# Down projections of a two-block model: sums staged earlier, two products kept in their forerunners' PSUM banks, next weights' low halves by VectorE

**Trace summary.** The page is one execution under the profiler, slowest core; times in us unless marked ns, Lnnn a source line. Parts: engine busy times, 40 slices in busy tenths (PEclk is TensorE's granted clock), DMA queues, the critical chain, the costliest instruction groups (busy, mean ns, idle before and its releaser), DMA issues.

```text
span 1858.9 us, 23413 instructions
## 1 busy us (share of the span) xinstructions
PE 1796.6 (97%) x9552; PEld 1498.6 (81%) x9552; DVE 1159.9 (62%) x1592; ACT 804.9 (43%) x1280; POOL 677.0 (36%) x420
## 2 busy tenths in 40 slices
PE   7999988999999999999999999989999999999897
PEld 7788977888887878777788888868788898888686
DVE  5686644333348845785457666779674466666797
ACT  6664344222226643557624433355333234333462
POOL 1434533333453034211134345533301334455431
PEclk9999999999999999999999999989999999999998
DMA  5112032455647532110134555475332236555652
GB/s 204 69 57 69 8 127 102 149 204 201 214 172 262 190 119 88 69 46 24 46 114 160 194 210 182 159 256 179 114 114 91 91 141 222 181 183 196 254 177 102
DMA packets 52360, 266.69 MB, mean 143 GB/s; under 512 B 5347, under 2 KB 8459, under 8 KB 29851
## 3 DMA queue, kind: packets, MB, share of 16 engines
q1 hardware_dynamic: 52252, 265.20, 40.9%
HBM read 228.43 MB, written 38.29 MB: 143 GB/s over the span
## 4 chain that ended last, share of the span: by engine, by line
PE 80%; DMA 7%; DVE 5%; POOL 5%; ACT 2%; issue 1%; SPq 1%; ACTq 0%; DVEq 0%
PE ps L665 23%; PE ps L666 23%; PE ps L667 23%; DMA w_sums<-extra 4%; DMA extra<-in_wbig 2%; PE ps L1271 2%; POOL wL L2886 1%; DMA extra<-w_sums 1%; PE ps L1238 1%; PE ps L1234 1%; PE ps L1256 1%; POOL extra L2855 1%; PE ps L745 1%; DVE wL L2111 1%; POOL extra L2853 1%
## 5 line engine op out<-in xcount | busy, mean ns | idle before, releaser
L665 PE MATMUL ps<-hH,wH 128*128 128x512 f32 (+1 forms) x1568 | 595.8, 380 | 4.4 <-DVE rows L2540 1.5
L667 PE MATMUL ps<-hH,wL 128*128 128x512 f32 (+1 forms) x1568 | 590.7, 377 | 0.0
L666 PE MATMUL ps<-hL,wH 128*128 128x512 f32 (+1 forms) x1568 | 590.6, 377 | 0.0
L2886 POOL TENSOR_TENSOR wL<-raw,wH 128x1024 fp32r<-128x1024 f32 (+2 forms) x86 | 207.5, 2435 | 507.8 <-ACT wH L1506 500.0
L665 PEld LDWEIGHTS ps<-hH,wH 128*128 128x128 f32 x1568 | 296.0, 189 | 59.5 <-DVE rows L2540 2.0
L667 PEld LDWEIGHTS ps<-hH,wL 128*128 128x128 f32 x1568 | 295.9, 189 | 54.3
L666 PEld LDWEIGHTS ps<-hL,wH 128*128 128x128 f32 x1568 | 296.1, 189 | 51.9
L1506 ACT ACTIVATE wH<-raw 128x1024 fp32r<-128x1024 f32 (+2 forms) x226 | 223.8, 1040 | 143.6 <-PE ps L667 140.9
L2111 DVE TENSOR_TENSOR wL<-raw,wH 128x1024 fp32r<-128x1024 f32 (+1 forms) x140 | 227.0, 1661 | 47.1 <-ACT wH L1506 47.1
L2686 DVE SCALAR_TENSOR_TENSOR ft<-ps,cols,ft 128x511 f32<-128x511 f32 (+1 forms) x176 | 131.5, 747 | 157.0 <-ACT ft L1934 153.7
L1934 ACT ACTIVATE ft<-ps,cols 128x512 f32<-128x512 f32 x88 | 60.6, 689 | 190.9 <-PE ps L667 190.9
(11 more groups left out here) (406 smaller groups left out, 2952.3 us busy)
## 6 DMA issues: line engine op xcount, KB each, us to landing
raw<-in_wbig SPq DMA_DIRECT2D x115, 1024.0 KB, 5.1
extra<-in_wbig SPq DMA_DIRECT2D x42, 1024.0 KB, 4.9
w_sums<-extra SPq DMA_DIRECT2D x33, 1024.0 KB, 8.4
raw<-w_sums SPq DMA_DIRECT2D x21, 768.0 KB, 6.3
extra<-w_sums SPq DMA_DIRECT2D x15, 768.0 KB, 6.2
rows<-in_rows SPq DMA_DIRECT2D x12, 512.0 KB, 6.4
raw<-in_wbig SPq DMA_DIRECT2D x18, 256.0 KB, 4.5
x<-in_x SPq DMA_DIRECT2D x8, 512.0 KB, 5.4
```

The source lines that it names most:

```text
L665: e.matmul(o, hi, m_hi, start=first, stop=False)
L666: e.matmul(o, hi, m_lo, start=False, stop=False)
L667: return e.matmul(o, lo, m_hi, start=False, stop=end)
L2886: e.tensor_tensor(wL[r][:, cs], raw[r][:, cs], wH[r][:, cs].bitcast(F32), ALU.subtract).then_inc(*low_pool.one(c, h))
```

**Old kernel.**

| what | value |
|---|---|
| time, median of 3 runs | 1866.67 us (1863.91 to 1867.5) |
| the profiled execution | 1860.74 us, its span 1858.9 us |
| TensorE (PE) busy | 1796.6 us, 97% of the span |
| VectorE (DVE) busy | 1159.9 us, 62% |
| ScalarE (ACT) busy | 804.9 us, 43% |
| GpSimd (POOL) busy | 677.0 us, 36% |
| chain that ended last | PE 80%, DMA 7%, DVE 5%, POOL 5%, ACT 2% |
| PE idle at the start of the first down projection (530 to 600 us) | 3.0 us, one wait for `wL` by VectorE |
| the same in the second (1195 to 1245 us) | 8.5 us, two waits, the longest 6.3 |
| the same in the third (1700 to 1775 us) | 7.9 us, two waits, the longest 5.7 |
| DVE busy between 1245 and 1290 us, within the second | 42.29 us of 45 |
| mean granted TensorE clock | 0.989 |

**Reference program.**

```python
f = (jax.nn.silu(h @ ffn_w_gate[l]) * (h @ ffn_w_up[l])) @ ffn_w_down[l]   # first block
x = x + rmsnorm(f, post_ffn_norm[l])
...
def conv_ffn(x, w_up, conv_w, w_down):                                     # second block, two layers
    h = causal_dwconv_2(x @ w_up, conv_w)
    g, v = jnp.split(h, 2, axis=-1)
    return (jax.nn.silu(g) * v) @ w_down
...
    f = conv_ffn(x, ffn_w_up[layer], ffn_conv_w[layer], ffn_w_down[layer])
    x = layer_norm(ALPHA * x + f, ln_g[layer, 1], ln_b[layer, 1])
```

**Patch.** While the up products run, SyncE issues the store and the next stage ahead of the weights of the next up chunk instead of behind them, and GpSimd makes the sums of a staged chunk before it waits for that chunk's branch tile. The first stage waits for the last chunk ahead of the up stage. The rows that the norm needs are loaded after the sixth chunk of down weights (`q == 5`) instead of ahead of the third.

P2 and P3 no longer start in cleared banks: they go on accumulating in the banks of P1 and P5, so that output halves 0 of the first two token tiles need no further add from `parts_f`, and the partial sum of P5 for half 1 is no longer formed by VectorE. P4 takes the banks of P6, and the transposes take other banks. The last four chunks of P2 and P3 are done in another order. The low halves of the chunk that follows a down projection (51 and 101) are made by VectorE instead of GpSimd, and its two halves are cast and subtracted around the last steps of the norm instead of between or after them. GpSimd's adds of the residual for the first two tiles wait for later chunks (12 and 13 instead of 8 and 10), and there is one instead of two for each of these tiles.

```diff
@@ -124 +124 @@
-BY_POOL = {1} | set(range(3, 19)) | set(range(51, 69)) | {101, 102} | set(range(111, 117))
+BY_POOL = {1} | set(range(3, 19)) | set(range(52, 69)) | {102} | set(range(111, 117))
@@ -587 +587 @@
-        def ring_free(c):
+        def ring_free(c, h):
@@ -591 +591 @@
-                return dn.pe.at(n, "done", 26) if c in (51, 101) else dn.pe.at(n, "P3", 1)
+                return dn.pe.at(n, "done", 26 + h) if c in (51, 101) else dn.pe.at(n, "P3", 1)
@@ -619 +619 @@
-                return ((4, 5), (6, 7), (2, 3), (4, 5))[i][j]
+                return ((6, 7), (4, 5), (0, 1), (6, 7))[i][j]
@@ -663,0 +664,6 @@
+            def three_more(o, hi, lo, m_hi, m_lo, end):
+                e.matmul(o, hi, m_hi, start=False, stop=False, skip_group_check=True)
+                e.matmul(o, hi, m_lo, start=False, stop=False, skip_group_check=True)
+                return e.matmul(o, lo, m_hi, start=False, stop=end, skip_group_check=True)
@@ -754 +760 @@
-                banks = {"P1": (4, 5), "P5": (2, 3), "P7": (0, 1), "P6": (6, 7), "P4": (4, 5), "P2": (6, 7), "P3": (0, 1)}
+                banks = {"P1": (4, 5), "P5": (2, 3), "P7": (0, 1), "P6": (6, 7), "P4": (6, 7), "P2": (4, 5), "P3": (2, 3)}
@@ -777 +783 @@
-                    bank[banks["P5"][j]] = [dn.dve.at(n, "P5", j)]
+                    bank[banks["P5"][j]] = [dn.dve.at(n, "C22", j)]
@@ -786,0 +793,2 @@
+                    if p != "P4":
+                        return three_more(ps[banks[p][j]][:, :], hi[:, ms], lo[:, ms], w_half(wH, v)[:, ns], w_half(wL, v)[:, ns], end)
@@ -809 +817 @@
-                            m = part_b(v, p, 0, j, v == 6, False)
+                            m = part_b(v, p, 0, j, False, False)
@@ -816,10 +824,11 @@
-                    for vs in ((13, 14), (15, 16)) if j == 0 else ((14, 15), (13, 16)):
-                        for p in ("P2", "P3"):
-                            for v in vs:
-                                ready_b(v)
-                                m = part_b(v, p, 0, j, False, v == 16)
-                            if j == 1 and vs == (14, 15) and p == "P3":
-                                m.then_inc(*dn.pe.one(n, "done", 26))
-                            if v == 16:
-                                m.then_inc(*dn.pe.one(n, p, j))
-                    bank[banks["P2"][j]] = [dn.dve.at(n, "P2", j)]
+                    if j:
+                        for v in (14, 15):
+                            for p in ("P2", "P3"):
+                                m = part_b(v, p, 0, j, False, False)
+                            m.then_inc(*dn.pe.one(n, "done", 12 + v))
+                    for p in ("P2", "P3"):
+                        for v in (13, 16) if j else (13, 14, 15, 16):
+                            ready_b(v)
+                            m = part_b(v, p, 0, j, False, v == 16)
+                        m.then_inc(*dn.pe.one(n, p, j))
+                    bank[banks["P2"][j]] = [dn.dve.at(n, "P2", j)] if n else [res.act.at("f", "sq", j, 0), res.dve.at("f", "scaled", j, 0)]
@@ -1375 +1384,7 @@
-            return dn.dve.at(n, ("P2", "P3")[h] if i < 2 else ("P4", "C22")[h], i % 2)
+            if i < 2 and h == 0:
+                return dn.pe.at(n, "P2", i)
+            return dn.dve.at(n, "P3" if i < 2 else ("P4", "C22")[h], i % 2)
+        def branch_half(i, h):
+            return q4v(ps[4 + i][:, :]) if i < 2 and h == 0 else part(i, h)
@@ -1487,0 +1503,3 @@
+                if n < 2:
+                    split_done.add(DOWN[n] + 12)
+                    high_half(DOWN[n] + 12, 0)
@@ -1490 +1508 @@
-                    split(DOWN[n] + 12)
+                    high_half(DOWN[n] + 12, 1)
@@ -1501,6 +1519,9 @@
-                r = c % 2
-                for h, cs in enumerate(halves_of(c)):
-                    w.wait_ge(*landed[r].at(c))
-                    if c >= 2:
-                        w.wait_ge(*ring_free(c))
-                    e.activation(wH[r][:, cs], raw[r][:, cs], ACT.Copy).then_inc(*cast.one(c, h))
+                for h in range(2):
+                    high_half(c, h)
+            def high_half(c, h):
+                r, cs = c % 2, halves_of(c)[h]
+                w.wait_ge(*landed[r].at(c))
+                if c >= 2:
+                    w.wait_ge(*ring_free(c, h))
+                e.activation(wH[r][:, cs], raw[r][:, cs], ACT.Copy).then_inc(*cast.one(c, h))
@@ -1793 +1814 @@
-                    e.activation(junk_f, part(i, h), ACT.Square, accum_out=st[:, a:a + 1]).then_inc(*res.act.one("f", "sq", i, h))
+                    e.activation(junk_f, branch_half(i, h), ACT.Square, accum_out=st[:, a:a + 1]).then_inc(*res.act.one("f", "sq", i, h))
@@ -2062 +2082,0 @@
-                    partial("P5", j, ("P5", 2), part(j, 1), part(j, 1))
@@ -2079 +2099 @@
-                add_last(2, 0, "P4", 4)
+                add_last(2, 0, "P4", 6)
@@ -2083 +2103 @@
-                add_last(3, 0, "P4", 4)
+                add_last(3, 0, "P4", 6)
@@ -2094,2 +2114,5 @@
-                    add_last(i, 0, "P2", 6)
-                    add_last(i, 1, "P3", 0)
+                    add_last(i, 0, "P2", 4)
+                    add_last(i, 1, "P3", 2)
+                    if n < 2 and i == 0:
+                        split_done.add(DOWN[n] + 12)
+                        low_half(DOWN[n] + 12, 0)
@@ -2096,0 +2120,2 @@
+                    if n < 2 and i == 0:
+                        low_half(DOWN[n] + 12, 1)
@@ -2108,4 +2133,7 @@
-                r = c % 2
-                for h, cs in enumerate(halves_of(c)):
-                    w.wait_ge(*cast.at(c, h))
-                    e.tensor_tensor(wL[r][:, cs], raw[r][:, cs], wH[r][:, cs].bitcast(F32), ALU.subtract).then_inc(*low_dve.one(c, h))
+                for h in range(2):
+                    low_half(c, h)
+            def low_half(c, h):
+                r, cs = c % 2, halves_of(c)[h]
+                w.wait_ge(*cast.at(c, h))
+                e.tensor_tensor(wL[r][:, cs], raw[r][:, cs], wH[r][:, cs].bitcast(F32), ALU.subtract).then_inc(*low_dve.one(c, h))
@@ -2506 +2534 @@
-                w.wait_ge(*half_done(0, i, h))
+                w.wait_ge(*(res.act.at("f", "sq", i, 0) if i < 2 and h == 0 else half_done(0, i, h)))
@@ -2508 +2536 @@
-                e.tensor_tensor(whole(scaled_f, i)[:, 4 * h:4 * h + 4, :], part(i, h), q4v(rows[0][:, 512 * h:512 * h + 512]), ALU.mult).then_inc(*res.dve.one("f", "scaled", i, h))
+                e.tensor_tensor(whole(scaled_f, i)[:, 4 * h:4 * h + 4, :], branch_half(i, h), q4v(rows[0][:, 512 * h:512 * h + 512]), ALU.mult).then_inc(*res.dve.one("f", "scaled", i, h))
@@ -2512,2 +2540,3 @@
-                w.wait_ge(*(dn.dve.at(0, "C22", i - 2) if i > 1 else dn.dve.at(0, "P5", i)))
-                e.tensor_tensor(part(i, h), part(i, h), q4v(ps[bank + i % 2][:, :]), ALU.add).then_inc(*dn.dve.one(0, name, i % 2))
+                if i > 1 or h:
+                    w.wait_ge(*dn.dve.at(0, "C22", i % 2))
+                    e.tensor_tensor(part(i, h), part(i, h), q4v(ps[bank + i % 2][:, :]), ALU.add).then_inc(*dn.dve.one(0, name, i % 2))
@@ -2712 +2740,0 @@
-                    w.wait_ge(*dn.pool.at(d, "x", i, 1))
@@ -2713,0 +2742 @@
+                        w.wait_ge(*dn.pool.at(d, "x", i, 1))
@@ -2715 +2744 @@
-                    w.wait_ge(*dn.pool.at(d, "x", i, 0))
+                    w.wait_ge(*(dn.pool.at(d, "x", i, h) if i > 1 or h else ffn.act.at("x", d - 1, i)))
@@ -2833,0 +2863,2 @@
+                    if m % 2 == 0:
+                        weight_sums(n, m // 2)
@@ -2842,2 +2872,0 @@
-                    if m % 2 == 0:
-                        weight_sums(n, m // 2)
@@ -2867,2 +2896,2 @@
-                        w.wait_ge(*(dn.dve.at(n, "C22", i - 2) if i > 1 else dn.dve.at(n, "wlo", 8 + 2 * i)))
-                        for h in (1, 0):
+                        w.wait_ge(*(dn.dve.at(n, "C22", i - 2) if i > 1 else dn.dve.at(n, "wlo", 12 + i)))
+                        for h in (1, 0) if i > 1 else (1,):
@@ -3072 +3101 @@
-                    for p in conv_start(n - 1) if n else ffn_start():
+                    for p in [*(conv_start(n - 1) if n else ffn_start()), chunk_done(DOWN[n] - 23)]:
@@ -3083 +3111,0 @@
-                split(c0 + 1)
@@ -3089 +3116,0 @@
-                    run(feat_side(c0 + m, split, none))
@@ -3092,0 +3120 @@
+                    run(feat_side(c0 + m, split, none))
@@ -3123 +3151 @@
-            def down(n):
+            def down(n, load_rows):
@@ -3125,0 +3154,2 @@
+                    if q == 5:
+                        load_rows()
@@ -3223,3 +3253,6 @@
-            w.wait_ge(*ffn.dve.at("a", 38))
-            e.dma_start(rows[0][:, :], spread("rows", 1, 2)).then_inc(*D["row"].one("f"))
-            down(0)
+            def row_f():
+                w.wait_ge(*ffn.dve.at("a", 38))
+                e.dma_start(rows[0][:, :], spread("rows", 1, 2)).then_inc(*D["row"].one("f"))
+            down(0, row_f)
@@ -3263 +3296 @@
-            def ln_stage(n, a, b):
+            def ln_rows(n):
```

(4 more changed lines are left out.)

**Predicted.** TensorE (97% busy) was taken to bound the kernel, so only its idle moments count; terms of 14, 2, 3 and 4 us made 23, minus 5 for new waits, so 18 us less: 1849 us, range 1839 to 1861.

**Outcome.** Faster: a run takes 1.6% less time than it did.

The changed kernel takes 1834.93 us (median of 4 runs, 1831.2 to 1835.51), the kernel before 1865.29 us (4 runs, 1859.93 to 1867.5): a ratio of 0.9837 with a 95% interval of 0.9812 to 0.9863. The two profiled executions, 1860.74 and 1835.51 us with spans of 1858.9 and 1833.5 us, differ by 25.4 us only; the traces can account for no more than that.

A forecast was written before the change was run, and what follows sets the result against it.

The forecast's parts named there:

- The standstill of the third chunk: Third chunk's load at each down projection: issued some 5 us earlier, removing most of the wait, 3 + 6 + 5 = 14 us.
- The second chunk: VectorE preparing the second chunk: sums stop slowing it, perhaps 1 us in each of two projections, 2 us.
- The clock: Reduced clock after standstills: 3 us gained over both conv projections, less than the rows offer, since VectorE may set the pace.
- The new waits: Deduction of 5 us: TensorE arrives earlier at VectorE's work, and the new order asks for last chunks sooner.
- The last chunks' new order: Last four chunks of each tile: asked for sooner, counted within the 5 us deducted for waits coming back.
- The ends and the next weights: Projection ends and following weights: VectorE takes over GpSimd's low halves, two adds per projection vanish; 4 us over three projections.
- first part: Projection ends: 2.3 us waiting for VectorE's low halves, with GpSimd's adds no longer beside the normalisations; within the 4 us.
- second part: Weights after a projection: 2.0 us waiting for GpSimd's low halves, which VectorE takes over; within the 4 us.
- The danger named: Up products: queue waits for sums and stores, delaying some 30 chunks, and banks hold products too; 1875 us, slower 0.04.

**Why the prediction was right in its direction and wrong in its size.**

**What made the kernel faster.** At the start of each down projection TensorE stood still, because the load of the third chunk of down weights was held in SyncE's queue behind the last sums, their store and the loads of the rows, and then shared the transfers with them: in the second projection it was issued 6.2 us after the last branch tile was there and landed 9.6 us later, and in the changed kernel it is issued at once and lands in 5.3 us. Moving sums, stores and rows out of its way, and nothing else (the staging part of the change), made the kernel 29.3 us faster, against 30.4 us for the whole change; all the rest of the change without this part gave 4.0 us. Holding that load back again in the changed kernel cost 17.0 us.

**The standstill of the third chunk** was forecast to give 14 us. It gave all of it, 15.0 (3.0, 6.3 and 5.7 us in the three projections, now none). Right. With the rows alone moved the kernel gained 13.2 us, with sums and stores alone moved 26.7, since either makes the load earlier.

**The second chunk**, whose low halves (`wL`, what rounding a weight to its high half leaves over) VectorE makes while GpSimd works beside it, was forecast to give 2 us, since GpSimd's sums would no longer slow VectorE there. Its waits fell from 2.2 and 2.3 us to 0.9 and 1.0, which is 2.5. In the second projection the three subtractions of VectorE for this chunk took 6.3 us before and 4.7 us after; with the rows alone moved the wait stayed at 2.2 us, in the changed kernel with only the third chunk's load held back it was 0.8. Right.

**The clock** was forecast to give 3 us, although the losses that the trace showed were larger, on the ground that VectorE, nearly always busy there, would set the pace instead. This is a step that failed: the clock gave 7.0 us. It fell to half after three standstills at the starts (1.6, 2.0 and 1.9 us lost) and after one of 2.6 us near the end of the third projection (3.0 us lost), and the loss behind this last one I had not looked at. The changed kernel still loses 1.5 us, in the chunks after the first projection, so that 7.0 of 8.5 us were gained. With the standstills gone matmuls run at the full clock at the starts of the second and third projection, and VectorE did not hold them up.

The Trainium skill, page "TensorE: Matmul & The Clock Gate", section "What's actually happening", has the array's clock halved after idleness and released by activity, with no levels between. The traces agree as to the levels (steps of 0.227 and 0.43 us). In the kernel before a standstill of 3.0 us left the clock up while one of 2.2 us did not: the length alone did not decide.

**The new waits**, a deduction of 5 us, are the step that failed worst, for no wait in the trace stood behind them, only that VectorE was busy for 42.29 of 45 us in a stretch of the second projection, and in that same stretch TensorE was busy throughout. TensorE does arrive earlier at VectorE's work, but VectorE had been waiting for the same load (9.1 us idle) and moves forward with it. With only sums, stores and rows moved, TensorE's waits in the second halves of the projections (the chunks with P4, P2 and P3) are what they were before, 2.2 and 2.8 us. The last chunks' new order, feared for asking for them sooner, leaves one wait of 0.4 us in each projection. The new waits that did come, in the chunks that follow a projection, have another cause (below).

**The ends and the next weights** were forecast to give 4 us and gave about 0.7 in the profiled pair: 4.0 us less waiting in the second halves, against 3.3 us more for the chunks that follow. That is a mis-sized term: its first part came as forecast, its second went the other way. In the first part GpSimd's adds of the residual no longer run beside VectorE's norm. Before, in the third projection (timelines of GpSimd and of VectorE: start, length, engine, line):

```profile
1826.15 4.48 POOL L2870 TENSOR_TENSOR x<-x,parts_f 128x512 f32<-128x512 f32 x2 [4.41 <-DVE wL L2038]
```

```profile
1827.38 2.12 DVE L2735 SCALAR_TENSOR_TENSOR x<-x,st,rows 128x1024 f32<-128x1024 f32 x1
1829.42 4.56 DVE L2038 TENSOR_TENSOR wL<-raw,wH 128x1024 fp32r<-128x1024 f32 x3
```

and in the changed kernel, where GpSimd's adds run from 1809.2 us on:

```profile
1805.55 1.28 DVE L2764 SCALAR_TENSOR_TENSOR x<-x,st,rows 128x1024 f32<-128x1024 f32 x1
1806.75 3.49 DVE L2059 TENSOR_TENSOR wL<-raw,wH 128x1024 fp32r<-128x1024 f32 x3
```

The last step of the norm and the three low halves behind it are 1.9 us shorter, of the 2.6 us that TensorE waited there. The third projection with its tail is 4.8 us shorter in the changed kernel than with only sums, stores and rows moved (114.8 against 119.6), low clock included. The adds, the banks and the new order of the chunks were not run one by one, so how they share this is not shown. In the second part the low halves of the chunk after a projection, now on VectorE, delayed the norm after the first projection, and with GpSimd making them again the kernel took 1830.8 us, 4.1 less. I had booked the move of these halves as a gain because TensorE was seen waiting for GpSimd's, and had not followed what waits for VectorE in that place.

On this the Trainium skill, page "SBUF — State Buffer", section "Who interferes with whom", says that a VectorE instruction with two SBUF inputs contends with a GpSimd instruction that reads SBUF, while one with at most one SBUF input, outside VectorE's two-port modes, does not. The trace of the kernel before agrees: beside GpSimd's sums, from 1201.6 to 1208.2 us, the low half of a branch chunk, with two such inputs, took 2.32 us, against 1.22 in the changed kernel, while a pair of convolution steps that read a PSUM bank and one tile of SBUF took 1.53 us, as it does elsewhere.

**The sum.** By the profiled pair the terms are 15.0 + 2.5 + 7.0 + 0.7 = 25.2 us, with no deduction, against 14 + 2 + 3 + 4 - 5 = 18. The other 5 us of the measured 30.4 are in no term: the profiled execution of the kernel before took 1860.7 us, 4.6 below its median, that of the changed kernel 0.6 above its own, and the forecast started from the median with waits read from that faster execution. The kernel before spreads over 1858.2 to 1869.5 us in 13 runs, the one with sums and stores alone moved over 1837.7 to 1838.8 in 4. That standstills on a busy queue vary and so cost more on average than in the profiled execution would explain it; this is argued, not shown.

**The danger named** for the other side, that SyncE would hold up the weights of the up products, did not come: with only sums, stores and rows moved, the stretches from the first projection to the second and from there to the third, which hold those products, are 3.2 and 11.2 us shorter, which is what the standstills and the clock gave, and no wait shows in the up products. The banks that VectorE hands on did not hold the products up either: in the changed kernel the second halves show no wait but the 0.4 us for low halves.

**What to carry to other kernels.**

When an engine stands still for a load, look at what the load's queue issued just before it and what those transfers were waiting for; moving work that was not urgent out of the way was worth the whole standstill here (15.0 us), and with it most of what the clock had cost behind the standstills. Do not deduct for waits that might come back unless a row shows an engine that will not move forward with the rest. A wait for a slow engine is no reason to give its work to a faster one before it is known what stands behind that engine's place in the order: here it was a norm, and behind the norm the next load.

**What the runs showed of the hardware that was not expected.**

- The same 768 KB load from the staging buffer landed in 9.6 us with a 1 MB store and 1 MB of rows issued in the 3 us ahead of it, in 6.7 us with the store alone ahead, and in 5.3 us with neither, although in this last case the next load was issued 0.5 us behind it and in the others 2.1 and 4.0 us behind.
- The first projection starts at 551.7 to 555.9 us in eight profiled executions, though nothing was changed ahead of the feed-forward stage, and from 553.4 to 555.3 us in two kernels that are the same up to there; two profiled executions are therefore best compared by stretches.
- A standstill of TensorE of 2.2 us (at 1209.4 us) was followed by 1.6 us lost at half the clock (granted at 0.57 over the next 4 us), one of 3.0 us (at 569.4 us) and one of 2.3 us (at 1737.4 us) by none (1.00 over the next 5.7 us). With the rows alone moved, one of 3.1 us at the same place as the 3.0 (at 567.6 us) was followed by 1.5 us lost.
